# Modulation rows on four column quarters of TensorE's array, without split or VectorE sums; x and ctx loaded first

## The chip, the cores and the metric

One core of one Trainium2 chip runs the whole kernel. The metric is the device time of one execution in microseconds (us).

## The reference

Two model blocks on 256 rows of width 1024, in float32. The change lies in the first. There two conditioning vectors, c and c_ctx, make the modulation:

```
mod_x = (silu(c) @ w_mod + b_mod)[:, None, :]
mod_c = silu(c_ctx) @ w_mod + b_mod
sh1x, sc1x, g1x, sh2x, sc2x, g2x = split(mod_x, 6, axis=-1)
hx = modulate(rmsnorm(x, norm1_g), sh1x, sc1x)
hc = modulate(rmsnorm(ctx, norm1_g), sh1c, sc1c)
```

w_mod is 1024 x 6144: 24 MB for two vectors. hx and hc are projected by w_in (1024 x 2304), then come attention of 256 queries over 512 keys (four differential and eight grouped heads), w_out, the gate g1x, a second modulated norm, and PEER: eight heads pick 16 of 16384 experts for each row, whose two rows of 1024 numbers are gathered. The second block (Fourier mix, windowed attention, a gated MLP with a convolution, in two layers) follows.

## The kernel before

Every engine's program is written out by hand, in order, with counted semaphores; there is no scheduler. SyncE issues the loads in the order of its code, through a ring of four slots of 2 MB (128 partitions x 4096 numbers). A slot's next load waits (b1_used) until its last reader is done. Slots 0 to 18 carry, in this order: four modulation slices of 512 columns (i = 0 to 3, shifts and scales of the first norm, halves 0, 2, 1, 3 of the columns), then five projection weights (IN_SLOT) mixed with six modulation slices (MODB_SLOT, i = 4 to 9), two of w_out, two modulation slices (i = 10, 11).

A modulation slice is eight contraction steps k of 128. It is computed in three ways:

- i = 0 to 3: steps 0 to 3 as float32 products (mod_raw, L856; stationary is sil2, four columns with the two silu vectors, moving the 128 x 512 weights), steps 4 to 7 with weights split by ScalarE (first_high, L463) and VectorE (first_rest, L469) into two halves of fp32r (mod_parts, L866, L868). ScalarE copies the rows out (mod_row_out, L1526), mod_cols (L837) turns them into columns, VectorE adds the bias (mod_bias, L1951).
- i = 4 to 9: VectorE multiplies and adds (mod_part, L484 once, L486 seven times a slice, 48 in all), in the projections (13), behind them (8) and in attention (27, MODB_PARTS); mod_total (L845 for i = 4, 5, L848 for the others) sums over partitions with ones.
- i = 10, 11: mod_rows (L829), eight float32 products, behind attention.

TensorE in order: warm-up (L822), modulation 0 to 3 with the transposes of the normalised rows between (norm1_tiles, L878), then 18 weight pieces of 1 MB or less (projected, L894 to L896; three fp32r products for one, pieces split by L507 and L514). Piece p needs its low half (in_lo) and, in the first weight, the rows split by ScalarE (rows_high, L1543) and VectorE (rows_rest, L1968, L1971), which need the gains (first_gains, modA_ready): tiles 0 to 3 need slices 0 and 1, tiles 4 to 7 slices 2 and 3. Then the turning of q and k (L415), and attention in 16 iterations m: scores(m + 2) (L959, two products of 64 partitions each), turn(m) (L972; waits for VectorE's attn_probs, L2052 to L2057, or its release), values(m - 1) (L983, L988), and what stands behind them: mod_total, from m = 10 on w_out (L1005). Then norm 2, the first query, and VectorE's first_topk, whose indices let GpSimd issue the first gather (L787). The gathers use 13 buffers; some lie in the ring and wait for w_out and for mod_rows of i = 10 and 11.

A float32 product shows in the trace as two instructions (the sixteen of L829 are eight products).

## Time and profile before

| what | value |
|---|---|
| median of 3 runs | 1476.4 us (1474.19 to 1476.65) |
| span of the profiled execution | 1473.2 us, 17547 instructions |
| the profiled execution's own time | not printed apart from its span; the lowest run is 1.0 us above that span, the median 3.2 |
| TensorE busy | 1336.7 us, 91% |
| VectorE / ScalarE / GpSimd busy | 73% / 41% / 19% |
| HBM read | 414.20 MB, 282 GB/s over the span |
| gathers (queue 0) | 268.45 MB, 44.0% of 16 engines' span |
| chain that ended last | TensorE 55%, VectorE 21%, DMA 14% |

Busy time of TensorE is modelled and runs over the true end of a product, so the start of the next instruction is the better measure. Shares over the span mix stages with different limits; the stages are read one by one below.

### The profile page before, as it was taken

Reading aid. Unit: us, or ns where it says so; the run is one execution under the profiler, and the core shown is the slowest. Engines: PE = TensorE matmul, PEld = TensorE weight load, DVE = VectorE, ACT = ScalarE, POOL = GpSimd, SP = SyncE. Lnnn points to the kernel's source line nnn. Section 1 sums busy time; section 2 is a strip of 40 time slices with the busy share of each in tenths; the row PEclk is TensorE's granted clock in tenths of the full one; section 3 lists DMA queues with packets and bytes.
Section 4 is the critical chain, followed back from the end, with each engine's and each line's share of the span. In section 5 each row is a group of like instructions: output and inputs, shape, how many; then the busy total and the mean of one; then the engine's idle time right before and its main releaser. Section 6 shows DMA issues by size and latency. Waiting matters only on the chain.

```text
span 1473.2 us, 17547 instructions
## 1 busy us (share of the span) xinstructions
PE 1336.7 (91%) x6216; PEld 915.8 (62%) x6216; DVE 1077.4 (73%) x2271; ACT 599.0 (41%) x1234; POOL 280.0 (19%) x263
## 2 busy tenths in 40 slices
PE   9998899997887879697997798999999999999998
PEld 3876664553443424253443346679999877899987
DVE  6698857877676677776667777878887577788864
ACT  5344733222222122222222126565665455666642
POOL 0000004544444343344444420000000000000000
PEclk9999999999898989898898899999999999999999
DMA  9624458999999999999999986434445433345530
GB/s 393 266 114 200 157 210 332 420 421 422 421 421 421 422 421 421 421 415 421 418 421 410 418 367 259 172 115 172 172 172 200 165 120 147 115 180 196 197 144 29
DMA packets 50439, 416.38 MB, mean 283 GB/s; under 512 B 5552, under 2 KB 5680, under 8 KB 7088
## 3 DMA queue, kind: packets, MB, share of 16 engines
q0 software_dynamic: 36864, 268.45, 44.0%
q1 hardware_dynamic: 13488, 146.82, 26.1%
q8 instruction: 49, 0.80, 0.2%
q14 instruction: 38, 0.31, 0.1%
HBM read 414.20 MB, written 1.05 MB: 282 GB/s over the span
## 4 chain that ended last, share of the span: by engine, by line
PE 55%; DVE 21%; DMA 14%; issue 5%; ACT 3%; POOL 2%; DVEq 0%; SPq 0%; POOLq 0%; ACTq 0%
PE ps L1186 9%; DMA ring<-in_uv,ids 7%; PE ps L1473 6%; PE ps L1474 6%; PE ps L1475 6%; DMA arena<-in_uv,ids 5%; PE ps L1265 4%; PE ps L1267 4%; PE ps L1266 4%; DVE ring L2222 4%; DVE arena L2222 2%; DMA ring<-in_b1w 2%; PE ps L1005 2%; PE ps L894 2%; PE ps L896 2%
## 5 line engine op out<-in xcount | busy, mean ns | idle before, releaser
L1186 PE MATMUL ps<-ring,arena 128*128 128x512 f32 x632 | 295.7, 618 | 50.4 <-ACT arena L1701 50.3
L1186 PEld LDWEIGHTS ps<-ring,arena 128*128 128x128 f32 x632 | 123.0, 198 | 213.4 <-issue 145.5
L2222 DVE CUSTOM_DVE_ANT_0 ring<-ring,arena 128x1024 f32<-128x1024 f32 x158 | 190.4, 1222 | 87.0 <-DMA ring<-in_uv,ids 86.4
L1186 PE MATMUL ps<-arena 128*128 128x512 f32 x392 | 189.7, 630 | 46.1 <-ACT arena L1701 46.0
L588 DVE TENSOR_TENSOR arena_r<-ring,arena_r 128x1024 fp32r<-128x1024 f32 x152 | 185.2, 1223 | 57.7 <-ACT arena_r L573 57.0
L787 POOL DMA_INDIRECT ring<-in_uv,ids x158 | 173.8, 1100 | 229.7 <-PE ps L1186 186.7
L1473 PE MATMUL ps<-hH,arena_r 128*128 128x256 f32 x704 | 199.5, 283 | 0.0
L1474 PE MATMUL ps<-arena_r 128*128 128x256 f32 x704 | 199.3, 283 | 0.0
L1475 PE MATMUL ps<-hH,arena_r 128*128 128x256 f32 x704 | 199.3, 283 | 0.0
L573 ACT ACTIVATE arena_r<-ring 128x1024 fp32r<-128x1024 f32 x152 | 158.9, 1053 | 60.7 <-PE ps L1267 58.6
L787 POOL DMA_INDIRECT arena<-in_uv,ids x98 | 105.7, 1078 | 354.6 <-issue 245.7
L1186 PEld LDWEIGHTS ps<-arena 128*128 128x128 f32 x392 | 77.9, 202 | 150.2 <-issue 93.8
L2222 DVE CUSTOM_DVE_ANT_0 arena<-arena 128x1024 f32<-128x1024 f32 x98 | 118.3, 1223 | 53.5 <-DMA arena<-in_uv,ids 53.2
L1701 ACT ACTIVATE arena<-cst,wts 128x128 f32<-128x128 f32 x256 | 87.5, 393 | 133.5 <-DVE wts L2215 82.8
L1474 PEld LDWEIGHTS ps<-arena_r 128*128 128x128 f32 x704 | 135.2, 192 | 0.0
L1473 PEld LDWEIGHTS ps<-hH,arena_r 128*128 128x128 f32 x704 | 135.2, 192 | 0.0
L1475 PEld LDWEIGHTS ps<-hH,arena_r 128*128 128x128 f32 x704 | 135.2, 192 | 0.0
L1697 ACT ACTIVATE gel<-dots 128x4 f32<-128x4 f32 (+2 forms) x68 | 13.9, 205 | 234.9 <-DVE dots L2222 234.7
L1265 PE MATMUL ps<-arena_r 128*128 128x512 f32 x240 | 95.0, 396 | 1.7 <-DVE arena_r L643 1.6
L1267 PE MATMUL ps<-arena_r 128*128 128x512 f32 x240 | 93.6, 390 | 0.0
L1266 PE MATMUL ps<-arena_r 128*128 128x512 f32 x240 | 93.5, 389 | 0.0
L1856 ACT ACTIVATE arena<-ps,lps 128x256 f32<-128x256 f32 x88 | 49.7, 564 | 96.7 <-DVE arena L2483 56.5
(336 smaller groups left out, 2040.4 us busy)
## 6 DMA issues: line engine op xcount, KB each, us to landing
ring<-in_lw SPq DMA_DIRECT2D x39, 2048.0 KB, 8.3
ring<-in_b1w SPq DMA_DIRECT2D x14, 2048.0 KB, 8.6
ring<-in_b1w SPq DMA_DIRECT2D x9, 1024.0 KB, 16.7
ring<-in_lw SPq DMA_DIRECT2D x8, 1024.0 KB, 5.9
wqb<-in_wq SPq DMA_DIRECT2D x5, 1024.0 KB, 8.9
arena<-in_wq SPq DMA_DIRECT2D x3, 1024.0 KB, 10.0
ring<-in_uv,ids POOLq DMA_INDIRECT x158, 17.1
ring<-in_lw SPq DMA_DIRECT2D x2, 1088.0 KB, 10.0
```

Source lines behind the costliest of these rows:

```text
L573: nc.scalar.activation(high_of(l, p), piece_raw(p), ACT.Copy).then_inc(w_hi, 1)
L588: nc.vector.tensor_tensor(low_of(l, p), piece_raw(p), high_of(l, p).bitcast(F32), ALU.subtract)\
L787: pool.indirect_dma_start(pairs_at[at], None, uv, bass.IndirectOffsetOnAxis(ap=ids[:, c, k:k + 1], axis=0))\
L1186: last = nc.tensor.matmul(ps[:, 4 + 2 * c + b, :], diag[:, k % 4, :], vrows[place(n, k)][:, b * 512:(b + 1) * 512], start=False, stop=(clo ...
L1265: nc.tensor.matmul(dst, ah, high_of(l, p)[:, cols_], start=first, stop=False, skip_group_check=True)
L1266: nc.tensor.matmul(dst, ah, low_of(l, p)[:, cols_], start=False, stop=False, skip_group_check=True)
L1267: last = nc.tensor.matmul(dst, al, high_of(l, p)[:, cols_], start=False, stop=end, skip_group_check=True)
L1473: nc.tensor.matmul(dst, high, hH[:, k, :], start=(k == 0), stop=False)
L1474: nc.tensor.matmul(dst, high, hL[:, k, :], start=False, stop=False)
L1475: last = nc.tensor.matmul(dst, low_of(l, p)[:, k * P:(k + 1) * P], hH[:, k, :], start=False, stop=(k == KD - 1))
L1701: nc.scalar.activation(diag[:, k % 4, :], ident, ACT.Copy, scale=wts[:, c, k:k + 1])\
L2222: V.tensor_tensor_reduce(out=urows[at], in0=urows[at], in1=hrow[:, c, :], scale=1.0, scalar=0.0, op0=ALU.mult, op1=ALU.add, accum_out=dots ...
```

## The change

- All twelve slices go through one mod_rows: eight float32 products, step k written to partitions 32 (k mod 4) and on of the bank, with a stationary operand of 32 columns (sil2, two vectors and zeros). Steps k and k + 4 add up in one quarter. No weight is split, VectorE sums nothing.
- mod_row_out copies all 128 partitions; mod_cols multiplies by `sums`, which adds the four quarters. For i = 4 and 5 (the gate g1) mod_gate makes one product with `first`, a copy of one column of `sums` on all columns.
- SyncE loads ctx and x ahead of the slots, and the first half of the keys' weight (pieces 0, 1) behind slot 1, into slot 0's first half, once mod_rows(0) is done (keys_in). The five projection weights are slots 4 to 8, the modulation's slots 9 to 14.
- TensorE runs mod_rows(2) and (3) between the parts of pieces 0 and 1, mod_rows(4), (5) and mod_gate(4), (5) behind the four pieces of the last weight, and mod_rows(6) to (9) in iterations 0, 2, 4, 6 with their mod_cols in 1, 3, 5, 7.

The diff, cut to its core (the new constant `sums` is 1 where the partition mod 32 is the column):

```diff
-IN_SLOT = (4, 5, 7, 9, 11)
-MODB_SLOT = (6, 8, 10, 12, 13, 14)
+IN_SLOT = (4, 5, 6, 7, 8)
+MODB_SLOT = (9, 10, 11, 12, 13, 14)
+MOD_ROWS = 32
...
-MODB_UNIT = (0, 2, 6, 9, 12)
-MODB_BANK = (7, 7, 7, 7, 5)
-MODB_EARLY = 21
-MODB_PARTS = (2, 2, 2, 2, 2, 2, 2, 2, 3, 3, 3, 2, 0, 0, 0, 0)
+MODB_ROWS_AT = (0, 2, 4, 6)
+MODB_COLS_AT = (1, 3, 5, 7)
...
-        sil2 = small(8, 4)
+        sil2 = rot[:, 0:2, :].rearrange("p a b -> p (a b)").rearrange("p (k m) -> p k m", k=KD)
+        first = rot[:, 2, :]
...
         def mod_row(i):
             if i >= MOD_A + MOD_B:
-                return modrow_c[0:2, :]
-            return modrow[0:4, i % 2, :]
...
+                return modrow_c
+            return modrow[:, i % 2, :]
+        def mod_slot(i):
+            if i < MOD_A:
+                return i
+            return MODB_SLOT[i - MOD_A] if i < MOD_A + MOD_B else i + IN1 + OUT1
...
-                if q == 0:
+                if p == 0:
+                    act.wait_ge(keys_in, 16)
+                elif q == 0 or p == 2:
...
             def b1_used(n):
                 if n < MOD_A:
-                    sp.wait_ge(a_raw, n + 1)
-                    sp.wait_ge(a_lo, 2 * (n + 1))
+                    sp.wait_ge(mod_used, n + 1)
                 elif n in IN_SLOT:
                     sp.wait_ge(in_lo, in_end(IN_SLOT.index(n)))
                 else:
-                    sp.wait_ge(mod_sum, KD * (MODB_SLOT.index(n) + 1))
+                    sp.wait_ge(mod_used, MOD_A + MODB_SLOT.index(n) + 1)
...
+            sp.dma_start(ctxr, ctx.rearrange("(c p) d -> p c d", p=P)).then_inc(ctx_in, 16)
+            sp.dma_start(xr[:, :, :], x.rearrange("(c p) d -> p c d", p=P)).then_inc(x_in, 16)
             for n in range(B1_SLOTS):
-                if n >= RING:
+                if n > RING:
                     b1_used(n - RING)
                 w = 2048 if n == IN_SLOT[1] else SLOT
-                at = SLOT // 2 if n < MOD_A else 0
-                if at:
+                at = SLOT // 2 if n <= MOD_A else 0
+                if n == 2:
+                    b1_used(0)
+                    sp.dma_start(ring[:, 0, 0:at], b1w[RING, :, 0:at]).then_inc(keys_in, 16)
+                if n < MOD_A:
                     sp.dma_start(ring[:, n, 0:at], b1w[n, :, 0:at]).then_inc(half_in[n], 16)
                 sp.dma_start(ring[:, n % RING, at:w], b1w[n, :, at:w]).then_inc(slot_in[n % RING], 16)
-                if n == 1:
-                    sp.dma_start(ctxr, ctx.rearrange("(c p) d -> p c d", p=P)).then_inc(ctx_in, 16)
-                    sp.dma_start(xr[:, :, :], x.rearrange("(c p) d -> p c d", p=P)).then_inc(x_in, 16)
...
-                    pool.wait_ge(mod_used, 1)
+                    pool.wait_ge(mod_used, MODS - 1)
                 elif at == 6:
-                    pool.wait_ge(mod_used, MOD_C)
+                    pool.wait_ge(mod_used, MODS)
                 elif at == 13:
...
             def mod_rows(i, bank):
-                n = i + IN1 + OUT1
-                wait_slot(pe, n)
+                if i < MOD_A:
+                    pe.wait_ge(half_in[i], 16)
                 for k in range(KD):
-                    last = nc.tensor.matmul(ps[0:2, bank, :], sil2[:, k, 0:2], slot(n)[:, k, :],
-                                            start=(k == 0), stop=(k == KD - 1))
+                    if k == (KD // 2 if i < MOD_A else 0):
+                        wait_slot(pe, mod_slot(i))
+                    rows = slice((k % 4) * MOD_ROWS, (k % 4 + 1) * MOD_ROWS)
+                    last = nc.tensor.matmul(ps[rows, bank, :], sil2[:, k, :], slot(mod_slot(i))[:, k, :],
+                                            start=(k < 4), stop=(k >= 4), skip_group_check=True)
                 last.then_inc(mod_used, 1)
             def mod_cols(i, bank, at=0):
-                pe.wait_ge(modrow_out, i + 1 if i < MOD_A else i + 1 - MOD_B)
+                pe.wait_ge(modrow_out, i + 1)
                 for jj in range(4):
                     last = nc.tensor.matmul(ps[:, bank, at + 2 * jj:at + 2 * jj + 2], mod_row(i)[:, jj * P:(jj + 1) * P],
-                                            con("sum4")[0:4, :] if i < MOD_A else ident[0:2, 0:2], start=True, stop=True)
+                                            con("sums"), start=True, stop=True)
                 last.then_inc(modcol_done, 1)
-            def mod_total(i, bank):
-                pe.wait_ge(mod_sum, KD * (i + 1))
-                if i < 2:
-                    nc.tensor.matmul(ps[:, bank, :], ones, macc[:, i % 2, :], start=True, stop=True).then_inc(modcol_done, 1)
-                    return
-                for jj in range(4):
-                    last = nc.tensor.matmul(ps[:, bank, 2 * jj:2 * jj + 2], macc[:, i % 2, jj * P:(jj + 1) * P],
-                                            ones[:, 0:2], start=True, stop=True)
-                last.then_inc(modcol_done, 1)
-            def mod_raw(i, bank):
-                pe.wait_ge(half_in[i], 16)
-                for k in range(4):
-                    last = nc.tensor.matmul(ps[0:4, bank, :], sil2[:, k, :], slot(i)[:, k, :], start=(k == 0),
-                                            stop=False, skip_group_check=True)
-                last.then_inc(a_raw, 1)
-            def mod_parts(i, bank):
-                for p in (2 * i, 2 * i + 1):
-                    pe.wait_ge(a_lo, p + 1)
-                    for kk in range(2):
-                        k, cols_ = 4 + 2 * (p % 2) + kk, slice(kk * 512, (kk + 1) * 512)
-                        nc.tensor.matmul(ps[0:4, bank, :], sil4[:, k, :], wHa[p % PIECES][:, cols_],
-                                         start=False, stop=False, skip_group_check=True)
-                        last = nc.tensor.matmul(ps[0:4, bank, :], sil4[:, k, :], wLa[p % PIECES][:, cols_],
-                                                start=False, stop=(k == KD - 1), skip_group_check=True)
-                    last.then_inc(a_used, 1)
+            def mod_gate(i, bank):
+                pe.wait_ge(first_ready, 1)
+                pe.wait_ge(modrow_out, i + 1)
+                nc.tensor.matmul(ps[:, bank, :], first, mod_row(i), start=True, stop=True).then_inc(modcol_done, 1)
...
-            pe.wait_ge(sil4_ready, 2)
-            for i in range(2):
-                mod_raw(i, 4 + i)
-                mod_parts(i, 4 + i)
+            mod_rows(0, 4)
+            pe.wait_ge(rows_ready, 1)
+            norm1_tiles(0, 1, 2)
+            mod_rows(1, 5)
             mod_cols(0, 6)
             mod_cols(1, 7)
-            mod_raw(2, 4)
-            pe.wait_ge(rows_ready, 1)
-            norm1_tiles(0, 1, 2)
-            mod_parts(2, 4)
-            mod_raw(3, 5)
+            pe.wait_ge(mod_out, 2)
             norm1_tiles(3)
+            pe.wait_ge(n1_lo, 2)
+            projected(0, (0, 1), False)
+            mod_rows(2, 3)
+            projected(0, (2, 3))
             mod_cols(2, 3)
-            mod_parts(3, 5)
-            pe.wait_ge(mod_out, 2)
-            pe.wait_ge(n1_lo, 2)
-            projected(0, (2, 3), False)
-            mod_cols(3, 3, 8)
-            projected(0, (0, 1))
+            pe.wait_ge(n1_lo, 4)
+            projected(1, (0, 1), False)
+            pe.wait_ge(mod_out, 3)
+            mod_rows(3, 3)
             norm1_tiles(4, 5)
-            pe.wait_ge(n1_lo, 4)
-            projected(1, IN_CHUNKS[0])
+            mod_cols(3, 3)
+            projected(1, (2, 3))
             norm1_tiles(6, 7)
             pe.wait_ge(mod_out, MOD_A)
...
-                if b == 4 and q == 1:
+                if b == 4 and q < 2:
                     pe.wait_ge(proj_act, 8)
-                    mod_total(0, 4)
+                    mod_rows(MOD_A + q, 4 + q)
+                elif b == 4:
+                    mod_gate(MOD_A + q - 2, 2 + q)
             pe.wait_ge(qk_ready, 1)
-            pe.wait_ge(mod_out, MOD_A + 1)
+            pe.wait_ge(mod_out, MOD_A + 2)
...
-                if m in MODB_UNIT:
-                    i = MODB_UNIT.index(m) + 1
-                    pe.wait_ge(mod_out, MOD_A + i)
-                    mod_total(i, MODB_BANK[i - 1])
+                if m in MODB_ROWS_AT:
+                    i = MOD_A + 2 + MODB_ROWS_AT.index(m)
+                    pe.wait_ge(mod_out, i)
+                    mod_rows(i, 7)
+                elif m in MODB_COLS_AT:
+                    mod_cols(MOD_A + 2 + MODB_COLS_AT.index(m), 7)
                 if m == 10:
                     pe.wait_ge(pv_out, 8)
-                    pe.wait_ge(mod_out, MOD_A + 5)
+                    pe.wait_ge(mod_out, MOD_A + MOD_B)
                     turned(0, range(4, KD), 7)
...
             def mod_row_out(i, bank):
-                if i < MOD_A:
-                    act.wait_ge(a_used, 2 * (i + 1))
-                else:
-                    act.wait_ge(mod_used, i + 1 - MOD_A - MOD_B)
-                if i >= MOD_A + MOD_B:
+                act.wait_ge(mod_used, i + 1)
+                if i > MOD_A + MOD_B:
                     act.wait_ge(modcol_done, i)
                 elif i >= 2:
                     act.wait_ge(modcol_done, i - 1)
-                nc.scalar.activation(mod_row(i), ps[0:4 if i < MOD_A else 2, bank, :], ACT.Copy).then_inc(modrow_out, 1)
+                nc.scalar.activation(mod_row(i), ps[:, bank, :], ACT.Copy).then_inc(modrow_out, 1)
             table(ACT.Sqrt)
-            first_high(act, 0, 1, 2)
-            mod_row_out(0, 4)
-            first_high(act, 3)
             act.wait_ge(ctx_in, 16)
             squares(ctxr, ss, 0)
             act.sem_inc(sq_done, 1)
+            roots(4, 1)
+            mod_row_out(0, 4)
             mod_row_out(1, 5)
-            roots(4, 1)
...
-            first_high(act, 4, 5)
             act.wait_ge(modA_ready, 1)
             rows_high(0)
             rows_high(1)
-            first_high(act, 6)
+            in_high(act, 0)
             rows_high(2)
-            first_high(act, 7)
-            mod_row_out(2, 4)
-            in_high(act, 0)
             rows_high(3)
             in_high(act, 1)
-            mod_row_out(3, 5)
+            mod_row_out(2, 3)
+            mod_row_out(3, 3)
             act.wait_ge(modA_ready, 2)
...
+            mod_row_out(MOD_A, 4)
+            mod_row_out(MOD_A + 1, 5)
...
+                if m in MODB_COLS_AT:
+                    mod_row_out(MOD_A + 2 + MODB_COLS_AT.index(m), 7)
...
-            first_rest(dve, 0, 1, 2, 3)
...
             mod_bias(0, 6)
             mod_bias(1, 7)
             first_gains(0)
-            first_rest(dve, 4, 5)
             rows_rest(0)
             rows_rest(1)
-            first_rest(dve, 6)
+            in_rest(dve, 0)
             rows_rest(2)
-            first_rest(dve, 7)
-            in_rest(dve, 0)
             rows_rest(3)
             in_rest(dve, 1)
-            dve.wait_ge(modcol_done, MOD_A)
             mod_bias(2, 3)
-            mod_bias(3, 3, 8)
+            mod_bias(3, 3)
             first_gains(1)
...
-            mod_part(dve, 0, 1, 2, 3)
             dve.wait_ge(in_used, in_end(0))
             rotated(0, 2, 1)
-            in_rest(dve, 7)
-            mod_part(dve, 4, 5)
-            in_rest(dve, 8)
-            mod_part(dve, 6, 7)
+            in_rest(dve, 7, 8)
             rotated(0, 3, 2)
-            in_rest(dve, 9, 10)
-            mod_part(dve, 8, 9, 10)
-            in_rest(dve, 11)
-            mod_part(dve, 11, 12)
+            in_rest(dve, 9, 10, 11)
...
             mod_bias(MOD_A, 4)
-            mod_part(dve, *range(13, MODB_EARLY))
+            mod_bias(MOD_A + 1, 5)
...
-                if m - 1 in MODB_UNIT:
-                    i = MODB_UNIT.index(m - 1)
-                    mod_bias(MOD_A + i + 1, MODB_BANK[i])
+                if m - 1 in MODB_COLS_AT:
+                    mod_bias(MOD_A + 2 + MODB_COLS_AT.index(m - 1), 7)
...
-                mod_part(dve, *range(part_at, part_at + MODB_PARTS[m]))
-                part_at += MODB_PARTS[m]
```

How instructions move. SyncE's queue at the start, the loads of the ring (of 128 x 2048 numbers, 1 MB), ctx (skb) and x (xr); before:

```order
L732 DMA ring<-in_b1w 128x2048
L733 DMA ring<-in_b1w 128x2048
L732 DMA ring<-in_b1w 128x2048
L733 DMA ring<-in_b1w 128x2048
L735 DMA skb<-in_ctx 128x2x1024
L736 DMA xr<-in_x 128x2x1024
L732 DMA ring<-in_b1w 128x2048
```

and with the change, where L703 is the keys' half slot:

```order
L694 DMA skb<-in_ctx 128x2x1024
L695 DMA xr<-in_x 128x2x1024
L705 DMA ring<-in_b1w 128x2048
L706 DMA ring<-in_b1w 128x2048
L705 DMA ring<-in_b1w 128x2048
L706 DMA ring<-in_b1w 128x2048
L703 DMA ring<-in_b1w 128x2048
```

ctx and x moved ahead of two slots, and the keys' half ahead of slots 2 and 3.

TensorE's queue in attention, from the last scores before iteration 0 (L959) to iteration 2, before:

```order
L959 MATMUL ps<-arena 128x512 x6
L972 MATMUL ps<-cst,arena 128x128 x4
L845 MATMUL ps<-wqb,wk 128x512
L959 MATMUL ps<-arena 128x512 x2
L972 MATMUL ps<-cst,arena 128x128 x8
L983 MATMUL ps<-arena 128x128 x4
L959 MATMUL ps<-arena 128x512 x2
L972 MATMUL ps<-cst,arena 128x128 x4
L988 MATMUL ps<-arena 128x64 x8
L848 MATMUL ps<-wk,wqb 128x2 x4
```

and with the change (L907 scores, L920 turn, L931 and L936 values, L802 mod_rows, L810 mod_cols):

```order
L907 MATMUL ps<-arena 128x512 x6
L920 MATMUL ps<-cst,arena 128x128 x4
L802 MATMUL ps<-ring,rot 32x512 x8
L907 MATMUL ps<-arena 128x512 x2
L920 MATMUL ps<-cst,arena 128x128 x8
L931 MATMUL ps<-arena 128x128 x4
L810 MATMUL ps<-cst,wqb 128x2 x4
L907 MATMUL ps<-arena 128x512 x2
L920 MATMUL ps<-cst,arena 128x128 x4
L936 MATMUL ps<-arena 128x64 x8
L802 MATMUL ps<-ring,rot 32x512 x8
```

Single sums became eight products in even iterations, and odd iterations have gained four small ones.

## Rows read from the trace of the kernel before

**Rows 1.** Windows by stage: busy us of each engine (instructions), TensorE's granted clock, DMA share.
```profile
core 0: us, PE busy (x) PEld busy (x) DVE busy (x) ACT busy (x) POOL busy (x), PEclk, DMA share, GB/s
0.00:37.65 37.65, 34.24 (x120) 13.64 (x121) 23.53 (x42) 20.20 (x30) 0.59 (x7) 0.95 0.97 394
37.65:51.55 13.90, 13.90 (x73) 11.54 (x73) 8.42 (x16) 4.91 (x9) 0.00 (x0) 1.00 0.88 372
51.55:120.36 68.81, 67.55 (x342) 56.83 (x340) 58.11 (x92) 22.87 (x35) 0.00 (x0) 1.00 0.34 129
126.36:138.10 11.74, 9.17 (x38) 4.40 (x38) 9.16 (x16) 4.72 (x13) 0.00 (x0) 0.85 0.24 100
138.10:162.21 24.11, 21.00 (x149) 15.74 (x149) 20.31 (x39) 15.07 (x42) 0.00 (x0) 1.00 0.68 262
162.21:205.35 43.14, 40.61 (x235) 27.35 (x235) 27.12 (x58) 26.08 (x64) 0.00 (x0) 1.00 0.62 240
205.35:224.85 19.50, 18.16 (x91) 11.71 (x91) 15.28 (x57) 6.89 (x15) 0.00 (x1) 1.00 0.00 1
232.00:236.00 4.00, 4.00 (x11) 0.77 (x9) 3.00 (x12) 1.69 (x3) 3.09 (x4) 1.00 0.79 268
236.00:260.00 24.00, 23.32 (x98) 11.81 (x97) 18.09 (x54) 8.63 (x19) 11.24 (x11) 1.00 1.01 421
260.00:860.00 600.00, 500.38 (x1258) 239.09 (x1257) 423.20 (x1041) 139.73 (x363) 259.46 (x238) 0.92 1.01 420
```

**Rows 2.** Chain of waits, 820 to 960 us: start, us, what.
```profile
842.60 17.52 DMA ring<-in_uv,ids
```

**Rows 3.** Timeline of GpSimd: start, us, instruction, idle before and what ended it.
```profile
224.85 1.08 POOL L787 DMA_INDIRECT arena<-in_uv,ids  x1 [223.71 <-issue]
231.46 0.94 POOL L787 DMA_INDIRECT ring<-in_uv,ids  x1 [4.30 <-PE ps L1005]
238.42 0.94 POOL L787 DMA_INDIRECT ring<-in_uv,ids  x1 [2.01 <-PE ps L829]
```

**Rows 4.** Timeline of ScalarE and VectorE in the load, merged by start.
```profile
8.96 2.00 ACT L463 ACTIVATE arena_r<-ring 128x1024 fp32r<-128x1024 f32 x2 [4.38 <-DMA ring<-in_b1w]
...
18.86 1.22 DVE L1931 CUSTOM_DVE_ANT_0 arena<-xr 128x1024 f32<-128x1024 f32 x1 [1.24 <-DMA xr<-in_x]
...
23.84 2.01 ACT L463 ACTIVATE arena_r<-ring 128x1024 fp32r<-128x1024 f32 x2 [1.82 <-DMA ring<-in_b1w]
...
24.18 1.41 DVE L1938 TENSOR_SCALAR arena<-xr,sm 128x1024 f32<-128x1024 f32 x2
25.50 0.23 DVE L1951 TENSOR_TENSOR sm<-ps,cst 128x8 f32<-128x8 f32 x2
...
27.35 1.94 ACT L1543 ACTIVATE arena_r<-ps,sm 128x256 fp32r<-128x256 f32 x4 [1.50 <-PE ps L878]
...
31.24 0.69 DVE L1971 TENSOR_TENSOR hH<-arena,arena_r 128x512 fp32r<-128x512 f32 x1
...
36.28 1.23 DVE L514 TENSOR_TENSOR wqb_r<-ring,skb_r 128x1024 fp32r<-128x1024 f32 x1 [0.20 <-ACT skb_r L507]
```

**Rows 5.** Timeline of TensorE in the load; a product of float32 counts as two.
```profile
18.94 1.94 PE L837 MATMUL ps<-cst,wqb 4*128 4x2 f32 x16
21.37 5.29 PE L856 MATMUL ps<-ring,sm 128*4 128x512 f32 x8 [0.48 <-DMA ring<-in_b1w]
```

**Rows 6.** Timeline of TensorE: mod_total, a pair of scores, mod_total, mod_rows.
```profile
133.15 1.60 PE L845 MATMUL ps<-wqb,wk 128*128 128x512 f32 x2
...
143.34 1.13 PE L959 MATMUL ps<-arena 64*128 64x512 f32 x4
...
158.30 1.00 PE L848 MATMUL ps<-wk,wqb 128*128 128x2 f32 x8
...
230.58 7.03 PE L829 MATMUL ps<-ring,sm 128*2 128x512 f32 x16
```

**Rows 7.** Timeline of ScalarE at the end of the projections.
```profile
120.56 2.06 ACT L1578 ACTIVATE arena<-ps 128x512 f32<-128x512 f32 x4 [14.62 <-PE ps L896]
```

**Rows 8.** Groups of instructions of VectorE, 0 to 205 us.
```profile
L486 DVE SCALAR_TENSOR_TENSOR wqb<-ring,sm,wqb 128x512 f32<-128x512 f32 x42 | 31.4, 749 | 1.0
```

More of the change, by code:

```diff
@@ L221, in program @@
         hL1b = area(0, 4, 512, of=arena_r)
-        wHa = [area(kb, PIECE, of=arena_r) for kb in (40, 44, 48)]
-        wLa = [area(kb, PIECE, of=arena_r) for kb in (52, 56, 60)]
         wH0 = [skb_r[:, 0:PIECE], area(62, PIECE, of=arena_r), area(66, PIECE, of=arena_r)]
@@ L237, in program @@
         kT = area(8, 5, 512)
-        macc = modrow
         E = area(18, 2, 2, 512)
@@ L778, in _ @@
         def _(pool):
-            nc.gpsimd.memset(sil2[:, :, 2:4], 0.0).then_inc(fills, 1)
+            nc.gpsimd.memset(sil2[:, :, 2:MOD_ROWS], 0.0).then_inc(fills, 1)
             nc.gpsimd.memset(zero, 0.0).then_inc(fills, 1)
```

44 lines of the change are left out of this document (4 added, 40 removed).

## The prediction

> **What bounds the kernel now.** First the windows by stage [rows 1], for which resource is full in which stage. Their bounds are starts of TensorE: 37.65 the first projection product, 51.55 piece 2, 120.36 the turning of q and k, 126.36 scores(0), 138.10 and 162.21 the scores in iterations 2 and 8, 205.35 the end of chunk 0's w_out; 224.85 is the first gather. From 236 to 860 us the DMA engines are full (share 1.01, some 420 GB/s): the expert rows are gathered, and nothing else sets the pace. The chain of waits [rows 2] agrees: it reaches the last gather's landing at 860 and goes on from there, so the stages behind it move with it. The time before thus has one number that counts, when the first gather is issued, 224.85 us by GpSimd's own rows [rows 3]. All behind it is a constant, but for the small holes in the DMA share before 236 us.
>
> Up to 224.85 the windows [rows 1] show one engine nearly always busy, TensorE: 13.90 of 13.90 us, 67.55 of 68.81, 21.00 of 24.11, 40.61 of 43.14. VectorE is the busier one nowhere after the load, though it comes close in attention (20.31 of 24.11). The first 37.65 us are different: they wait for data and for the modulation behind it. So the question is not how much VectorE is relieved, but what the change adds to TensorE's queue, and what it takes off the load.
>
> **The sum.** It is made against the profiled execution, whose span is 1473.2 us; the median of the runs, 1476.4, lies 3.2 above it, and I add the difference to that. The two are taken to move together.
>
> **1. The start, 8.5 us gained.** By [rows 4] the second MB of slots is there at 8.96, the eighth MB at 23.84: 2.48 us per MB. With ctx and x ahead, x lands as the second MB (9.0 instead of 18.86) and slot 1 as the sixth (18.9). From x to the last row scaled took 18.86 to 25.59 [rows 4], so rows are ready at 15.7 and out of the way. Behind 18.9 come the last half of mod_rows(1), at half clock since TensorE waits before it (1.4), two mod_cols, of which the row's copy is partly hidden (1.94 for the pair [rows 5], 22.3), bias and gains (25.50 to some 26.3 [rows 4], 23.1), two tiles of rows (27.35 to 31.93, 27.7), and the split piece 0 with its issue (36.28 to 37.65, 29.1). The keys' half slot is the seventh MB, there at 21.4: no longer the last. The first projection starts at 29.1, not at 37.65.
>
> **2. From there to the third piece, all of it lost again.** Before, this stretch is 13.90 us and TensorE fills it [rows 1]. It now also holds mod_rows(2) and (3) and a second mod_cols (0.97). What one mod_rows costs is shown by no row: from above 7.0 us, eight products as sixteen passes of 0.43 one after the other [rows 6]; from below 1.72, the same passes four at a time. The nearest row is the pair of score products on two row halves: four passes in 1.13 us, modelled end included, instead of 1.7 [rows 6], so passes of different parts run side by side, with 0.1 to 0.2 us lost once. I take 1.85. Clock: behind mod_cols and a short wait, eight passes took 5.29 us [rows 5] instead of 3.44, begun at the lower of the two granted levels (1.2 instead of 2.4 GHz); here that may cost 0 to 1.9, I take 0.9. TensorE's queue then ends at 29.1 + 13.9 + 3.7 + 0.97 + 0.9 = 48.6. But the second half of the gains now hangs on mod_rows(3), which stands behind half of piece 1. mod_cols(3) ends 3.6 us ahead of the queue's end (twelve products, eight transposes), at 45.0, and then come gains (0.8), rows 4 (2.85), piece 2 (1.15), rows 5 (1.7), issue 0.1: 51.6. Piece 2 started at 51.55. I book 0.5 later, between 3.0 earlier (the queue alone) and 3.0 later (clock and wait both bad).
>
> In words on the price, apart from the sum: the Trainium skill, "TensorE: Matmul & The Clock Gate", Part 3, has four row tiles at 3.07 and three column tiles at 2.38 times the speed of one. By 3.07 a mod_rows would be an estimated 2.3 us, and eight of them on the path would put the time some 3.5 us above my forecast. No run here shows it yet.
>
> **3. Projections, 4.2 us lost.** They are one unbroken row of products [rows 1], except 1.26 us around piece 12, whose cause (the squares of the GQA heads) the change leaves alone. mod_rows(4) and (5) go in between: 3.7. mod_gate(4) takes the place of mod_total(0), the same single product (0.86, two passes). mod_gate(5) is new, and the transposes now wait for it and for VectorE's bias (0.86 + 0.9); ScalarE needs 2.06 for the last four copies [rows 7] before it could empty a turned tile, which covers all but 0.5. The weights keep coming in time: no modulation slot stands between the projections' slots any more, and the DMA share is 0.34 here. VectorE loses thirteen products of 0.75 (42 + 6 of them in all [rows 8]) in this stretch and eight more behind it; it was not waited for there, so nothing.
>
> **4. Attention, 4.3 us lost.** Iterations 2 to 7 took 24.11 us, 8.04 a pair, 7.00 of them TensorE's [rows 1]; two of the three pairs hold a mod_total (eight small passes, 0.9 us without the modelled end [rows 6]), 0.6 on average. So 6.4 us a pair is attention's own. After, each pair adds a mod_rows (1.85), a mod_cols (0.97) and a wait of some 0.4: turn(m) needs VectorE's probabilities, and these stand behind mod_bias, which waits for the mod_cols just ahead. That is 9.6 a pair, 1.57 more, times three 4.7. VectorE's two or three products an iteration (1.5 to 2.3 us) are gone, but they can have caused no more than the 3.11 us of idle TensorE in this window, and that is used up in the 6.4. Iterations 0 and 1 (the lower clock there too, 0.85 on average [rows 1]; two passes of mod_total took 1.60 [rows 6]) get 1.6 longer by the same additions. Iterations 8 to 15 lose two mod_total (0.9 each) and some idle: 2.0 gained. 4.7 + 1.6 - 2.0 = 4.3. Bounds: the work alone is four mod_rows at 1.72 and four mod_cols for three mod_total, 8.1, and if all 5.7 us of idle in iterations 0 to 7 went against it, 2.5 - 2.0 = 0.5 is left; with mod_rows at 2.3 and every wait kept, 7.
>
> **5. From attention to the first gather, 19.50 us, nothing:** no instruction of it changes.
>
> **6. Behind the first gather, 0.9 gained.** mod_rows(10) and (11) shrink from 7.03 to 1.85 each, 10.4 us of TensorE. The gathers into the slot of mod_rows(10) were held 2.01 us by it [rows 3], and the DMA share has a hole of 0.8 us in 232 to 236 [rows 1]. This hole closes. Beyond it the engines are full either way.
>
> Sum: 0.5 + 4.2 + 4.3 - 0.9 = 8.1 later. Forecast 1476.4 + 8.1 = 1484.5.
>
> **The rivals.**
> (a) *The gathers do wait for the end of the modulation* (not slower). mod_rows(10) and (11) stand on the chain between the first gather and the second head's indices; were the DMA queue to run dry for lack of these, all 10.4 us would come back instead of 0.9: 1484.5 - 9.5 = 1475.0; with a part of (b) less. It decides as soon as the DMA share falls below 1 between 236 and 260. Against it: it is 1.01 there [rows 1].
> (b) *The head start holds, and VectorE was the brake in attention.* Part 2 ends 3.0 early, attention costs only its bound of 0.5: 1484.5 - 3.5 - 3.8 = 1477.2. For it: VectorE busy 84% in iterations 2 to 7, TensorE idle 3.11. Against: TensorE's queue gets more work everywhere, and an engine can't win back more than its idle.
> (c) *The quarters don't run at once.* In turn, a mod_rows stays 7.0: eight on the path cost 5.1 more each, 41, the start some 4: 1529. Two at a time 3.5 each, 13 more: 1497.5. For it: all quarters read all 128 partitions, and no row shows column parts side by side; the score pair is of row parts. The Trainium skill says in that Part 3 that a weight load overlaps running products only when its row group differs; by that rule each load here, of the same rows, would wait, and the time would lie on this side. In [rows 6] the loads of one mod_rows don't show between its passes.
>
> **How the numbers follow.** The forecast's case (slower by 3 to 15 us): 0.62. (c) 0.12, nearly all of it slower. (a) 0.14, faster 0.08 and same 0.06. (b) 0.12, same 0.08, and faster 0.04 where a part of (a) joins it. Faster than 1473.4 (0.2%, about what the runs can tell) 0.12; same 0.14; slower 0.74. The range, 1475 to 1498, takes in the bounds of parts 2 to 4 and two at a time, and leaves out the serial case and the far part of (a) and (b), some 0.18.
>
> **What would show it.** Right: first projection at 28 to 31 us, piece 2 at 49 to 54 with TensorE waiting for VectorE's rows just before, each mod_rows 1.7 to 2.3 us, scores(0) at 129 to 134, pairs of 9 to 10 us, the first gather at 231 to 237, DMA full from there, and the span of what follows unchanged. Wrong: a first gather before 225, pairs under 8.5 us, mod_rows at 3.5 us or more, or a distance from first gather to end that has shrunk by more than 2 us.

## The result and the profile after

The changed kernel takes 1486.4 us (median of 4 runs, 1486.0 to 1487.7); the kernel before, run beside it, 1475.5. The ratio is 1.0079, 95% interval 1.0067 to 1.0091: 11 us slower. The profiled execution has a span of 1484.2 us, 11.0 above that of before. All times by stage below are of the profiled executions.

First the windows by stage of the changed kernel. Their bounds are the same events as in [rows 1]: first projection product 28.45, piece 2 52.74, turning of q and k 127.66, scores(0) 132.57, iteration 2 at 145.53, iteration 8 at 173.69, end of chunk 0's w_out 215.21, first gather 235.06. The last window but one is the stretch that answers to 232 to 236 of before.

```profile
core 0: us, PE busy (x) PEld busy (x) DVE busy (x) ACT busy (x) POOL busy (x), PEclk, DMA share, GB/s
0.00:28.45 28.45, 17.38 (x80) 10.25 (x81) 12.38 (x30) 12.36 (x21) 0.79 (x7) 0.80 0.94 376
28.45:52.74 24.29, 21.75 (x112) 14.80 (x113) 9.62 (x19) 7.11 (x14) 0.00 (x0) 0.88 0.93 383
52.74:127.66 74.92, 72.84 (x373) 57.77 (x373) 45.81 (x73) 23.79 (x37) 0.00 (x0) 1.00 0.51 197
127.66:132.57 4.91, 4.12 (x37) 3.91 (x37) 3.23 (x7) 3.20 (x7) 0.00 (x0) 1.00 0.00 0
132.57:145.53 12.96, 10.76 (x60) 5.39 (x60) 6.68 (x12) 6.00 (x16) 0.00 (x0) 0.87 0.21 68
145.53:173.69 28.16, 27.20 (x205) 17.89 (x205) 12.22 (x27) 16.86 (x46) 0.00 (x0) 1.00 0.59 225
173.69:215.21 41.52, 38.83 (x219) 25.55 (x219) 18.18 (x44) 25.40 (x63) 0.00 (x0) 1.00 0.44 177
215.21:235.06 19.85, 18.50 (x92) 11.91 (x92) 15.32 (x57) 6.89 (x15) 0.00 (x0) 1.00 0.01 1
242.20:246.20 4.00, 1.24 (x12) 0.91 (x8) 2.72 (x11) 2.63 (x5) 3.08 (x4) 0.96 0.92 334
270.20:870.00 599.80, 495.73 (x1225) 233.98 (x1224) 420.72 (x1039) 139.42 (x363) 254.24 (x236) 0.92 1.01 419
```

Read beside [rows 1], the first window has shrunk by 9.20 us, and the second has grown by 10.39: the whole head start is gone at piece 2, and 1.19 more. The projections and the turning take 79.83 instead of 74.81 (+5.02), iterations 0 and 1 12.96 instead of 11.74 (+1.22), iterations 2 to 7 28.16 instead of 24.11 (+4.05), the rest of attention 41.52 instead of 43.14 (-1.62), and from there to the first gather 19.85 instead of 19.50 (+0.35). The first gather comes 10.21 us later. In iterations 2 to 7 VectorE's busy time falls from 20.31 to 12.22, and TensorE is busy 27.20 of 28.16. Relieving VectorE did win something back: TensorE's idle time there falls from 3.11 to 0.96 us, nearly all of it waits for VectorE's probabilities. But the work put into TensorE's queue is more than that. The waits, of before (138.10 to 162.21) and of the changed kernel (145.53 to 173.69):

```profile
PE ps L972 <- DVE arena L2057: 3.0, 3, 1.2
PE ps L920 <- DVE arena L1985: 1.0, 3, 0.3
```

The timeline of TensorE shows how. One row stands for each kind of place.

```profile
25.43 1.09 PE L826 MATMUL ps<-cst,arena 128*128 128x128 f32 x4 [3.64 <-DVE hH L1910]
28.45 0.77 PE L842 MATMUL ps<-skb_r,arena_r 128*128 128x512 f32 x1 [1.93 <-DVE wqb_r L483]
...
33.84 2.11 PE L802 MATMUL ps<-ring,rot 128*32 128x512 f32 x16
...
42.51 1.92 PE L802 MATMUL ps<-ring,rot 128*32 128x512 f32 x16
...
45.30 0.95 PE L810 MATMUL ps<-cst,wqb 128*128 128x2 f32 x8
...
52.74 0.47 PE L842 MATMUL ps<-arena_r 128*128 128x512 f32 x1 [2.28 <-DVE arena_r L1910]
...
125.76 1.02 PE L818 MATMUL ps<-wqb,rot 128*128 128x512 f32 x2
127.66 4.12 PE L410 MATMUL ps<-cst,arena 128*128 128x128 f32 x36 [0.88 <-DVE fg L1887]
132.57 1.99 PE L907 MATMUL ps<-arena 64*128 64x512 f32 x8 [0.79 <-ACT arena L428]
136.76 2.08 PE L907 MATMUL ps<-arena 64*128 64x512 f32 x4 [2.20 <-ACT arena L1556]
...
139.81 2.03 PE L802 MATMUL ps<-ring,rot 128*32 128x512 f32 x16
...
149.30 1.92 PE L802 MATMUL ps<-ring,rot 128*32 128x512 f32 x16
151.15 1.13 PE L907 MATMUL ps<-arena 64*128 64x512 f32 x4
```

L802 is mod_rows: 16 passes in 1.92 us, 1.85 from its start to that of the scores behind it (149.30 to 151.15), where [rows 6] have 7.03. The quarters do run at once. L842 is a projection product, L826 turns rows, L810 is mod_cols, L818 mod_gate, L410 turns q and k, L907 are scores. The row at 52.74 is piece 2, which waits 2.28 us for VectorE's rows; what they wait for is mod_cols(3), done at 46.25. And these are VectorE's and ScalarE's first steps behind it, from the merged timeline (bias, the last step of the gains, rows 4 high, rows 4 low, the split of a weight piece):

```profile
46.29 0.17 DVE L1890 TENSOR_TENSOR sm<-ps,cst 128x8 f32<-128x8 f32 x1 [6.39 <-PE ps L810]
...
46.70 0.17 DVE L1898 TENSOR_TENSOR sm<-sm,cst 128x8 f32<-128x8 f32 x1
...
46.90 1.02 ACT L1485 ACTIVATE arena_r<-ps,sm 128x256 fp32r<-128x256 f32 x2 [1.80 <-DVE sm L1898]
...
48.02 0.99 DVE L1907 TENSOR_SCALAR arena<-ps,sm 128x256 f32<-128x256 f32 x2 [1.16 <-ACT arena_r L1485]
...
49.78 1.22 DVE L483 TENSOR_TENSOR arena_r<-ring,arena_r 128x1024 fp32r<-128x1024 f32 x1
```

VectorE stood idle 6.39 us before the bias. Behind the first gather: GpSimd's timeline, to be read beside [rows 3].

```profile
235.06 1.08 POOL L757 DMA_INDIRECT arena<-in_uv,ids  x1 [233.73 <-issue]
...
241.35 0.94 POOL L757 DMA_INDIRECT ring<-in_uv,ids  x1 [3.97 <-PE ps L953]
...
246.60 0.93 POOL L757 DMA_INDIRECT ring<-in_uv,ids  x1 [0.30 <-issue]
```

The gather that mod_rows(10) held for 2.01 us is held no more. The four microseconds that answer to the hole in [rows 1] have a DMA share of 0.92 and 334 GB/s, where before had 0.79 and 268. So the hole is shallower but not closed. The last gather is issued at 874.72 us, 639.66 behind the first (638.84 before), and from it to the end are 609.5 us in both kernels.

### The profile page after: what moved, and what is told of

Read it like the earlier page. It is cut to its first block, busy times and chain, and to the rows that moved or that the text cites. A ratio compares the mean times of both kernels' runs of the same rounds, so it can differ in the third digit from the quotient of the medians.

```text
span 1484.2 us, 17666 instructions
## 1 busy us (share of the span) xinstructions
PE 1331.7 (90%) x6312; PEld 918.0 (62%) x6312; DVE 1034.6 (70%) x2214; ACT 594.8 (40%) x1232; POOL 275.7 (19%) x263
## 4 chain that ended last, share of the span: by engine, by line
PE 50%; DVE 22%; DMA 17%; issue 5%; ACT 3%; POOL 2%; DVEq 0%; SPq 0%; POOLq 0%; ACTq 0%
DMA ring<-in_uv,ids 11%; PE ps L1422 6%; PE ps L1420 6%; PE ps L1421 6%; DMA arena<-in_uv,ids 6%; DVE ring L2145 4%; PE ps L1212 4%; PE ps L1214 4%; PE ps L1213 4%; PE ps L1133 4%; DVE arena L2145 2%; PE ps L953 2%; PE ps L842 2%; PE ps L844 2%; PE ps L843 2%
## 5 line engine op out<-in xcount | busy, mean ns | idle before, releaser
L757 POOL DMA_INDIRECT ring<-in_uv,ids x158 | 170.7, 1080 | 234.7 <-PE ps L1133 194.7
```

The lines of the kernel that those rows point to most:

```text
L757: pool.indirect_dma_start(pairs_at[at], None, uv, bass.IndirectOffsetOnAxis(ap=ids[:, c, k:k + 1], axis=0))\
```

## The experiments

Times are medians (of 2 runs each for e7 and e8, of 4 to 11 for the others). The ratio is to the kernel before, run beside it on the same chip; beside the experiments that took 1474.9 to 1475.0 us. The last three columns are starts in one trace of each kernel. Small differences between versions are read from the ratios and from the traces.

| kernel | us | ratio (95%) | piece 2 | scores(0) | first gather |
|---|---|---|---|---|---|
| before | 1475.5 | 1 | 51.55 | 126.36 | 224.85 |
| changed | 1486.4 | 1.0079 (1.0067, 1.0091) | 52.74 | 132.57 | 235.06 |
| e1_sums_back | 1476.4 | 1.0011 (1.0002, 1.0020) | 52.84 | 127.72 | 226.01 |
| e2_early_rows | 1479.6 | 1.0030 (1.0020, 1.0039) | 47.52 | 127.33 | 228.53 |
| e3_both | 1470.9 | 0.9969 (0.9958, 0.9981) | 47.07 | 121.89 | 220.48 |
| e4_doubled | 1493.4 | 1.0121 (1.0105, 1.0136) | 52.59 | 133.98 | 243.60 |
| e5_gates_early | 1485.0 | 1.0075 (1.0061, 1.0088) | 52.73 | 132.18 | 234.64 |
| e6_tail_in_turn | 1485.6 | 1.0076 (1.0062, 1.0089) | 52.66 | 132.45 | 233.61 |
| e7_in_turn | 1538.5 | 1.0431 (1.0412, 1.0450) | 72.20 | 164.36 | 288.21 |
| e8_two_at_once | 1502.9 | 1.0190 (1.0171, 1.0209) | 59.98 | 143.68 | 252.34 |
| e9_hole | 1476.7 | 1.0012 (1.0003, 1.0021) | 46.89 | 126.67 | 225.99 |
| e10_hole_sums | 1469.7 | 0.9966 (0.9952, 0.9980) | 46.09 | 120.93 | 217.85 |

**e1_sums_back.** The middle of the change undone, its start and its tail kept.

```diff
-IN_SLOT = (4, 5, 6, 7, 8)
-MODB_SLOT = (9, 10, 11, 12, 13, 14)
+IN_SLOT = (4, 5, 7, 9, 11)
+MODB_SLOT = (6, 8, 10, 12, 13, 14)
...
-                    mod_rows(i, 7)
-                elif m in MODB_COLS_AT:
-                    mod_cols(MOD_A + 2 + MODB_COLS_AT.index(m), 7)
+                    mod_total(i, MODB_BANK[i - 1])
...
+                mod_part(dve, *range(part_at, part_at + MODB_PARTS[m]))
```

> Keeps of the change the start (x, ctx and the keys' half slot first, slots 0 to 3 in quarters) and the two behind the first gather in quarters; the six modulation slots of projections and attention go back to VectorE's sums and TensorE's totals, with the old places of the slots. Theory A (between the first projection and the first gather TensorE's queue sets the pace, so each product that the change puts into it costs its own time): piece 2 still starts 1.2 us later than before, everything from there to the first gather takes as long as before, so the 8.7 us that the change loses there come back: 1486.4 - 8.7 = 1477.7, first gather at 226.1. Theory B (the middle's loss is not the products but the later start that runs through it, and VectorE's sums would cost as much): 1482 to 1486. Rival C (VectorE's sums, begun on a VectorE that is now later with the rows, collide with the rows' splitting): 1479 to 1482, with TensorE waiting for VectorE in the projections.

Measured: the first gather at 226.01, and from piece 2 to it 173.17 us, as before (173.30) and not the 182.32 of the changed kernel. Theory A holds: nearly all of the loss sits in the middle, in the six row products and their turning. The edit also puts the slots back into their old order, but no trace of the three has a wait of TensorE for a load between piece 2 and the first gather, so the order is not what counts. What stays is the start's 1.2 us.

**e2_early_rows.** The same work, in another order.

```diff
             norm1_tiles(3)
+            mod_rows(2, 3)
             pe.wait_ge(n1_lo, 2)
             projected(0, (0, 1), False)
-            mod_rows(2, 3)
+            pe.wait_ge(n1_lo, 3)
+            mod_rows(3, 2)
+            mod_cols(2, 3)
             projected(0, (2, 3))
-            mod_cols(2, 3)
+            mod_cols(3, 3, 8)
+            norm1_tiles(4, 5)
             pe.wait_ge(n1_lo, 4)
-            projected(1, (0, 1), False)
-            pe.wait_ge(mod_out, 3)
-            mod_rows(3, 3)
-            norm1_tiles(4, 5)
-            mod_cols(3, 3)
-            projected(1, (2, 3))
+            projected(1, (0, 1, 2, 3))
```

> The changed kernel with mod_rows(2) in the hole before the first projection (TensorE idle 26.5 to 28.45 us, slot 2 landed at some 26.3) and mod_rows(3) behind half of piece 0 instead of half of piece 1. Theory A (the head start was lost because the second half of the gains hangs on mod_rows(3), which stands late in TensorE's queue): mod_cols(3) ends at 40 to 41 instead of 46.1, the wait of 2.28 us at piece 2 goes, piece 2 starts at 47.5 to 49.5 instead of 52.74, and all behind it moves with it: 1486.4 - 4 = 1482.4 (1481 to 1483.5). Rival (VectorE's rows 4 to 7 and splits, 2.85 us and more each, would be late anyway): piece 2 not before 51.5, 1485 to 1486.5.

TensorE's timeline in the load:

```profile
25.61 1.08 PE L826 MATMUL ps<-cst,arena 128*128 128x128 f32 x4 [3.64 <-DVE hH L1909]
26.62 1.94 PE L802 MATMUL ps<-ring,rot 128*32 128x512 f32 x8
28.76 1.93 PE L802 MATMUL ps<-ring,rot 128*32 128x512 f32 x8 [0.21 <-DMA ring<-in_b1w]
...
33.91 1.92 PE L802 MATMUL ps<-ring,rot 128*32 128x512 f32 x16
35.77 1.05 PE L810 MATMUL ps<-cst,wqb 128*128 128x2 f32 x8
...
39.53 0.95 PE L810 MATMUL ps<-cst,wqb 128*128 128x2 f32 x8
```

mod_rows(2) runs at half clock (two halves of 1.9 us) in a hole, and puts the first projection off to 30.63; its first twelve products then take 3.28 us instead of 5.39. The second mod_cols ends at 40.48 instead of 46.25, the wait at piece 2 is gone, and piece 2 starts at 47.52, 5.22 sooner. That is 4.03 ahead of before, of a head start of 9.20: the rest is spent on TensorE itself, which is busy for all of the 16.89 us from the first projection product to piece 2 (13.90 before) and began those 2.18 later than in the changed kernel. The time falls by 6.9, more than expected: the projections are unchanged (79.81 against 79.83), but iterations 0 and 1 take 11.63 instead of 12.96, which is the clock (below).

**e3_both.** The edits of e1 and e2 together.

> Both edits together: VectorE's sums back in the middle, mod_rows(2) and (3) early. Theory A: the two add up, 1486.4 - 8.7 - 4.0 = 1473.7 (1472 to 1475), below the kernel before (1475.5). Rival: VectorE gets to its first sums earlier or later without effect but its queue (rows 4 to 7, splits, sums) becomes the bound in the projections: 1476 to 1479.

Measured 1470.9, below the expected range. The first gather comes at 220.48, 14.58 us sooner than in the changed kernel, where e1 and e2 give 9.05 and 6.53: the two add up but for 1.0 us, and e2's 1.3 us from the clock in iterations 0 and 1 are not had here (11.81 us at a granted 0.86). The first gather is 4.4 us sooner than before, and this version is 0.3% faster than the kernel before, with the interval of its ratio below 1. VectorE's queue did not become the bound: from piece 2 to scores(0) it takes 74.82 us, the 74.81 of before.

**e4_doubled.**

```diff
+                twice = MOD_A + 2 <= i < MOD_A + MOD_B
-                for k in range(KD):
+                for k in list(range(KD)) * (2 if twice else 1):
```

> The changed kernel with each of the four mod_rows of attention done twice over in the same bank (the second pass over the slot starts the sums anew). Theory A (TensorE's queue is the bound in iterations 0 to 7, and a mod_rows costs its own 1.86 us from start to start): 4 x 1.86 = 7.4 us more, 1493.9, pairs of 9.39 become 11.2. Rival (the pairs are set by the chain through VectorE and ScalarE, copy, bias, probabilities, and the passes lie beside it): under 3 us more, 1486.5 to 1489.

TensorE's timeline in iteration 2:

```profile
150.86 1.90 PE L937 MATMUL ps<-arena 128*128 128x64 f32 x16
152.68 3.64 PE L803 MATMUL ps<-ring,rot 128*32 128x512 f32 x32
156.25 1.13 PE L908 MATMUL ps<-arena 64*128 64x512 f32 x4
```

The doubled row products take 3.64 us. Pairs take 11.10 us instead of 9.39, scores(0) to first gather 109.62 instead of 102.49: 7.13 more for four, 1.78 each. No wait absorbs them, so the chain through ScalarE and VectorE is not what spaces the iterations.

**e5_gates_early.**

```diff
-                if b == 4 and q < 2:
+                if b == 4 and q == 0:
                     pe.wait_ge(proj_act, 8)
-                    mod_rows(MOD_A + q, 4 + q)
-                elif b == 4:
-                    mod_gate(MOD_A + q - 2, 2 + q)
+                    mod_rows(MOD_A, 4)
+                    mod_rows(MOD_A + 1, 5)
+                elif b == 4 and q < 3:
+                    mod_gate(MOD_A + q - 1, 3 + q)
```

> The changed kernel with mod_rows(4) and (5) both behind the first value piece and mod_gate(4), (5) behind the second and third, so that the last bias is long done when the transposes of q and k come. Theory A (the last gate's product and the wait for its bias, 0.88 us of idle TensorE before the transposes at 127.66, cost time, but ScalarE's last copies need about as long before they could empty a turned tile): the transposes start some 1.3 us sooner after the last product, and take 0.9 to 1.1 longer; 1486.4 - 0.3 = 1486.1 (1485.7 to 1486.5). Rival (the wait is a loss of its own): all of the 1.3 us comes back, 1485.1, scores(0) 1.3 us sooner after piece 2 than the 79.8 us of the changed kernel.

TensorE's timeline from the last product to scores(0):

```profile
126.18 1.91 PE L410 MATMUL ps<-cst,arena 128*128 128x128 f32 x16
128.99 2.40 PE L410 MATMUL ps<-cst,arena 128*128 128x128 f32 x20 [0.90 <-ACT arena L428]
132.18 1.13 PE L908 MATMUL ps<-arena 64*128 64x512 f32 x4 [0.79 <-ACT arena L428]
```

The transposes start at once behind the last product, and then wait 0.90 us for ScalarE's copies, a wait that the changed kernel does not have. From piece 2 the transposes start 1.47 us sooner (73.45 instead of 74.92), but scores(0) only 0.38 (79.45 instead of 79.83). The median, 1485.0, is the rival's number, but the two ratios, 1.0075 and 1.0079, don't tell the kernels apart, and the rows, in one trace of each, speak for theory A.

**e6_tail_in_turn.** The quarters taken from mod_rows(10) and (11) alone.

```diff
+        def quarters(i):
+
+            return 1 if i >= MOD_A + MOD_B else 4
...
-                    rows = slice((k % 4) * MOD_ROWS, (k % 4 + 1) * MOD_ROWS)
+                    n = quarters(i)
+                    rows = slice((k % n) * MOD_ROWS, (k % n + 1) * MOD_ROWS)
...
-                                            start=(k < 4), stop=(k >= 4), skip_group_check=True)
+                                            start=(k < n), stop=(k >= KD - n), skip_group_check=True)
```

The lines left out narrow the copy and the turning to the quarters in use.

> The changed kernel with only mod_rows(10) and (11), behind the first gather, done one product after the other in one quarter (some 7.0 us each instead of 1.9). Theory A (the DMA engines are the bound behind the first gather; what the shorter rows free there closes a hole of at most 0.8 us in the DMA share): 1486.4 + 0 to 0.9. Rival (a) (the gathers wait for the end of the modulation somewhere): up to 10.2 us more, 1496.6.

GpSimd's timeline, the gather behind mod_rows(10), and below it the window of four microseconds that answers to 232 to 236 of before:

```profile
246.88 0.94 POOL L765 DMA_INDIRECT ring<-in_uv,ids  x1 [2.03 <-PE ps L811]
```

```profile
240.80:244.80 4.00, 4.00 (x11) 1.06 (x10) 2.67 (x11) 1.69 (x3) 3.09 (x4) 1.00 0.91 330
```

The wait of 2.0 us for mod_rows(10) is back, and it costs nothing: first to last gather takes 639.66 us here and 639.66 in the changed kernel. The hole in the DMA share is there with short rows (0.92, 334 GB/s) and with long ones (0.91, 330), and e3, with short rows, has it as deep as before (0.79, 276 GB/s from 227.60 to 231.60), so mod_rows(10) was never its cause. The trace of before could have told: the share is lowest from 232 to 233 us (0.36), while GpSimd's wait for mod_rows(10) lies behind it, from 236.41 to 238.42, at a share of 0.99. In time e6 is no slower either (1.0076 against 1.0079), though in its trace the first gather comes 1.45 us sooner, 1.33 of it by the clock in iterations 0 and 1 (below). Where the hole stands speaks for the 4 us that GpSimd waits one gather earlier, for w_out's products [rows 3]; that was not tried.

**e7_in_turn and e8_two_at_once.** As e6, for every mod_rows, with 1 and with 2 quarters.

> The changed kernel with every mod_rows in one quarter, eight products one after the other; only the 32 rows of that quarter are copied and turned. Theory A (four quarters run at once, and that is what a mod_rows of 1.93 us rests on): each takes 7.0 us; eight of them lie on the path between first projection and first gather, 8 x 5.1 = 41, some 4 more at the start: 1531, first gather at 280. Rival (a mod_rows is short for another reason, few columns of weights or a fast load): mod_rows stays near 2 us, 1486 to 1488.

> The same with two quarters in use, slices taking turns between them. Theory A (passes of different quarters run side by side, as many as there are quarters): a mod_rows takes 3.5 to 3.7 us, 8 x 1.7 = 13.5 more, 1500. Rival (two quarters already reach what four do, the limit being the reading of the rows): 2 us each, 1486 to 1488; or (pairs of quarters share one path) 7.0 each, 1531.

TensorE's timeline, mod_rows(0) and (1) of e7 (the first waits for its slot and runs partly at half clock), and below mod_rows(3) of e8:

```profile
11.93 8.66 PE L811 MATMUL ps<-ring,rot 128*32 128x512 f32 x16 [5.06 <-DMA ring<-in_b1w]
21.98 7.05 PE L811 MATMUL ps<-ring,rot 128*32 128x512 f32 x16
```

```profile
47.85 3.63 PE L811 MATMUL ps<-ring,rot 128*32 128x512 f32 x16
```

One mod_rows takes 7.05 us in one quarter, 3.63 in two, 1.92 in four: 1.94 and 3.67 times as fast, the modelled end of the last pass included. The first gather is 53.2 and 17.3 us later than in the changed kernel, of which eight rows on the path are 41.0 and 13.7, and the later first projection (37.56 and 31.66) 9.1 and 3.2; for e7 I had put 4 for that. The rest, 3.0 and 0.4, is not assigned. The Trainium skill, "TensorE: Matmul & The Clock Gate", Part 3, states 2.38 times for three column tiles. From that figure the estimate is 0.79 for each tile; two and four quarters here give 0.97 and 0.92. The same Part's rule that a weight load overlaps running products only when its row group differs does not hold for column quarters here: all 16 loads are of the same 128 rows, and the loads of mod_rows(3) in the changed kernel (42.51 to 44.37), the first eight of them within 0.16 us, stand beside its passes. It is not special to quarters: a projection product's load of 128 x 128 weights, 0.19 us from 46.66 on, also lies under the running product (46.66 to the next one's start at 46.89).

```profile
42.51 0.16 PEld L802 LDWEIGHTS ps<-ring,rot 128*32 128x32 f32 x8 [0.35 <-issue]
42.97 0.13 PEld L802 LDWEIGHTS ps<-ring,rot 128*32 128x32 f32 x4 [0.30 <-issue]
```

**e9_hole and e10_hole_sums.** One row product more in a hole: into the wait before scores(2) (2.20 us in the timeline above), on top of e2 and on top of e3.

```diff
             scores(1)
+            pe.wait_ge(mod_out, MOD_A + 2)
+            mod_rows(MOD_A + 2, 7)
             for m in range(16):
```

> e2_early_rows with one more mod_rows moved into a hole: mod_rows(6) goes from iteration 0, where it follows turn(0), to between scores(1) and scores(2), where TensorE waits 2.2 us for ScalarE's exponentials. Theory A (a row product in quarters costs time only where TensorE has no hole; in a hole it is free): 1.9 us less than e2_early_rows, 1479.6 - 1.9 = 1477.7; scores(0) to scores(4) 9.7 us instead of 11.63. Rival (turn(0) waits for VectorE's probabilities anyway, so that the hole only moves behind the product): nothing, 1479.6.

> e3_both with modulation slot 10 (the third of the six in the middle) taken from VectorE's sums and made on TensorE in quarters in that same hole, with mod_total(1) ahead of it; VectorE has 8 sums fewer, and its others are spread over iterations 1 to 11. Theory A (work in a hole is free, VectorE's waits in iterations 0 to 7 shrink a little): mod_total(1), 1.5 us in iteration 0, and some of the 3 to 4 us of TensorE's waits for VectorE come off: 1470.9 - 2.0 = 1468.9 (1467.5 to 1470). Rival (VectorE's waits come from its reductions and probabilities and not from the sums; slot 12 lands late, and VectorE stands in iteration 1): 1471 to 1473.

e10 has the same edit with `mod_total(1, 5)` ahead of it, the slot's eight sums taken from VectorE's list, and its turning in iteration 1. Rows of e9:

```profile
126.67 1.99 PE L906 MATMUL ps<-arena 64*128 64x512 f32 x8 [0.79 <-ACT arena L428]
128.59 1.92 PE L802 MATMUL ps<-ring,rot 128*32 128x512 f32 x16
130.86 1.13 PE L906 MATMUL ps<-arena 64*128 64x512 f32 x4 [0.35 <-ACT arena L1557]
```

In e9 scores(0) to scores(4) takes 9.78 us instead of 11.63: 1.85, all of the row product. The time falls by 2.9, more than that; 0.66 us of it stands in the trace at scores(0) already, ahead of the edit, where mod_rows(2) took less of its time at the lower clock (3.02 us instead of two halves of 1.9). In e10 the first gather comes at 217.85, 2.63 sooner than in e3, but 0.96 of that too stands at scores(0) already. The other 1.67 are from one trace of each, and the clock behind the wait, which differs between the two (0.86 in e3, 1.00 in e10), may be part of it. The medians differ by 1.3, and the intervals of the ratios overlap. So it is not shown that e10 is better than e3. Both e3 and e10 are faster than the kernel before.

## Why the prediction was right, and where its terms were off

Forecast 1484.5, measured 1486.4; the sum of the steps was 8.1 us, the profiled executions differ by 11.0. Of the 2.9 us missing, 1.7 are step 6, whose reading was wrong. That the forecast is off by only 1.9 is in part luck: it was added to 1476.4, and beside the changed kernel the one before took 1475.5.

**1. The start.** Taken 29.1 for the first projection, measured 28.45. The chain is the one booked, but for one link: mod_rows(1) ran whole at the full clock (granted 1.00, 17.90 to 19.84), since TensorE, busy with the transposes and its first half, did not stand idle before its second half. That half was booked at half clock.

**2. To piece 2.** Taken 0.5 later, measured 1.19. The mechanism is the one booked: the second half of the gains hangs on mod_rows(3). Of its chain, mod_cols(3) ended at 46.25 and not 45.0, since the first twelve products ran wholly at the lower clock (granted clock 0.50, that is 1.2 GHz, from 28.45 to 33.84, behind waits of 3.64 and 1.93 us; 5.39 us, where the next twelve, from 35.88 on, took 2.87): 2.5 us, where I took 0.9 between 0 and 1.9. The bound was too narrow. From there to piece 2 6.5 us were measured, 6.6 taken. e2 shows what the chain had eaten: piece 2 comes 5.22 sooner once mod_rows(2) and (3) stand earlier. The other half of the head start went into TensorE's own queue, much as booked (its end was taken at 48.6 us, and in e2 it is 47.52).

**3. Projections.** Taken 4.2, measured 5.02. Up to the last gate 4.21, where 3.7 was booked for two mod_rows: a mod_rows among projections costs 2.1 us, not 1.85, since it starts some 0.09 us late behind the product ahead (0.32 us from start to start, else 0.23), and the product behind it takes 0.34 instead of 0.23. The gate and its wait then cost 0.81 where 0.5 was booked; e5 confirms that ScalarE's copies cover most of it.

**4. Attention.** Taken 4.7 + 1.6 - 2.0 = 4.3, measured 4.05 + 1.22 - 1.62 = 3.65. Pairs 9.39 us, taken 9.6. Near, and e4 shows why: TensorE's queue is what spaces them.

**5.** Taken 0, measured 0.35.

**6. Behind the first gather.** Taken -0.9, measured +0.82. This step failed. The hole in the DMA share is not mod_rows(10)'s, as I had read from its place; e6 puts the long rows back, and the distance from first to last gather stays the same (639.66 in both). The prediction also took the landing at 860.12 in [rows 2] for the last gather's. It is that of a gather issued at 842.60, and the last is issued at 863.69; the step does not rest on it. The +0.82 is not the change's doing as far as shown: over the profiles of these kernels the distance from first to last gather lies between 638.8 and 640.4 us, with long rows or short.

**The price of a mod_rows** was taken as 1.85 us, from the pair of score products; measured 1.85 from start to start. **The rivals:** (a), the gathers waiting for the modulation, is refuted by e6; (b), VectorE as the brake in attention, by e1 and e4: relieving it took 2.0 of 3.0 us of waits off iterations 2 to 7, which the added work outweighs, and a part of its first half, a head start that holds, can be had by another order (e2: 4.03 us of 9.20); (c), quarters in turn or two at a time, by the rows at L802, and e7 and e8 show what it would have cost: 1538.5 and 1502.9 where 1529 and 1497.5 were worked out.

## What to carry to other kernels

A product made four times shorter is still dear if it goes into the queue of the engine that hardly waits, in place of work on one that does: first ask which engine is idle, then where. The same row product cost 1.8 to 2.1 us in a full queue and nothing in the hole of iteration 0 (e9), so what is worth keeping of such a change is found by placing each piece, not by taking it whole. A head start is kept only if the last input of the next stage comes earlier too; follow its chain before booking it.
